# Spreading the first norm over the first projections, halving two modulation groups around two norms, and ranking routed tokens in five products

### What is the reference?

```python
def layer(l, x, c, h0, conv0, S0, pos0):
    mod = silu(c) @ mod_w[l] + mod_b[l]
    sh1, sc1, gt1, sh2, sc2, gt2 = split(mod[:, None, :], 6, axis=-1)
    h = rmsnorm(x, norm1_g[l]) * (1.0 + sc1) + sh1
    u = h @ w_in[l]
    # ... RG-LRU over one half, HGRN2 over the other -> yA, yB, new states
    y = concatenate([yA, yB], axis=-1) @ w_out[l]
    x = x + gt1 * y
    h2 = rmsnorm(x, norm2_g[l]) * (1.0 + sc2) + sh2
    fo = swiglu(h2, ...) if l % 2 == 0 else moe_swiglu(h2, router_w, ...)
    return x + gt2 * fo

def moe_swiglu(h, router, w1, w3, w2):
    topv, topi = top_k(h @ router, 2)
    wts = softmax(topv)
    # out = sum over experts e of gate_e * swiglu(h, w1[e], w3[e], w2[e])
```

### What was edited?

- Two `w_in` slabs are loaded right after the first two modulation slabs, and layer 0's first modulation, shift and column blocks proceed in pairs of chunks between the single modulation slabs.
- The group of four ahead of the dense FFN, and the one ahead of layer 1's `w_in`, are each halved around the mean of squares at that place. Layer 1 keeps one group there instead of two; its other groups move to after blocks 11 and 17 and behind the mean of squares of the state output, and the broadcasts of the sample values 4 to 7 of layer 1 move into its output projection.
- The residual of the first block of the dense FFN's last pair begins when that block is done, not when both are.
- The ranks of all three token tiles are summed by five products instead of nine, rows of the third tile beyond the last token are masked, and the rows of the first lot are chosen from the ranks. The busy products change from 2 and 2 to 1 and 4.
- The activation table for the last lot is loaded at its fifth slab instead of ahead of it, and the gate weights of layer 0 are loaded later.

```diff
             projections(0, 1)
             sp.dma_start(xT[:, :, :], a["x"][:, :, :]).then_inc(s_xT, 16)
-            projections(1, FIRST)
+            projections(1, 2)
+            for j in range(EARLY_SLABS):
+                load(a["w_in"][0, ORDER_SLABS[j]], ("w_in", 0, j))
+            projections(2, FIRST)
...
                 mods[1] += 1
...
+            def project():
+
+                n = mods[0]
+                w = slab()[:, 0:2048].rearrange("p (k n) -> p k n", k=KC)
+                if n >= 2:
+                    pe.wait_ge(s_mev, n - 1)
                 for k in range(KC):
+                    strip = slice(k % 4 * STRIP, (k % 4 + 1) * STRIP)
+                    last = mm(mod_rows(n)[strip, :], cond_flat[:, k * COND:k * COND + STRIP], w[:, k, :],
+                              start=(k < 4), stop=(k >= 4))
+                last.then_inc(used, 1)
+                mods[0] += 1
+
+            def early(pair, blocks):
+
+                for j in blocks:
+                    s, n, _ = SLOT["w_in", 0, j // 2]
+                    pe.wait_ge(full[s], 16 * n)
+                    w = ring[:, s, 0:SLAB].rearrange("p (k n) -> p k n", k=KC)
+                    for k in (2 * pair, 2 * pair + 1):
+                        pe.wait_ge(s_h, k + 1)
+                        last = mm(ps[EARLY_BANKS[j]][:, 0:N], w[:, k, j % 2 * P:(j % 2 + 1) * P], hT[:, k, :],
+                                  start=(k == 0), stop=(k == KC - 1))
+                    if k == KC - 1:
+                        last.then_inc(s_up if j % 2 == 0 else used, 1)
+
+            begun_four = []
+
+            def project_four(g, chunks=range(KC)):
+
+                if chunks[0] == 0:
+                    begun_four[:] = [slab()[:, 0:2048].rearrange("p (k n) -> p k n", k=KC) for _ in range(4)]
+                    pe.wait_ge(s_mev, FIRST + 4 * g)
+                w = begun_four
+                for k in chunks:
                     for j in range(4):
                         last = mm(four_rows[j * STRIP:(j + 1) * STRIP, :], cond_flat[:, k * COND:k * COND + STRIP],
                                   w[j][:, k, :], start=(k == 0), stop=(k == KC - 1))
-                last.then_inc(used, 4)
+                if k == KC - 1:
+                    last.then_inc(used, 4)
 
             def turn_four(g):
 
...
-            project(2)
+            project()
+            project()
+            mean_square(0)
+            turn_rows()
+            turn_rows()
             warm(WARM[1])
-            project(1)
-            mean_square(0)
-            project(FIRST - 3)
+            early(0, (0, 1, 2))
+            project()
             turn_rows()
+            project()
+            project()
+            turn_rows()
+            turn_rows()
+            early(0, (3,))
+            early(1, (0, 1, 2))
+            project()
+            early(1, (3,))
+            turn_rows()
+            project()
+            project()
+            turn_rows()
+            turn_rows()
+            early(2, (0, 1, 2, 3))
+            early(3, (0, 1, 2, 3))
+            for _ in range(EARLY_SLABS):
+                next(uses)
 
...
@@ -725,28 +766,12 @@
 
             def layer(l):
                 for g in BEFORE_IN[l]:
-                    project_four(g)
-                for g in BEFORE_IN[l]:
-                    turn_four(g)
-                early = len(EARLY_BANKS) if l == 0 else 0
-                first = []
-                for j in range(early):
-                    if j % 2 == 0:
-                        first.append(slab()[:, 0:SLAB].rearrange("p (k n) -> p k n", k=KC))
-                    for k in range(EARLY_CHUNKS):
-                        pe.wait_ge(s_h, k + 1)
-                        mm(ps[EARLY_BANKS[j]][:, 0:N], first[j // 2][:, k, j % 2 * P:(j % 2 + 1) * P], hT[:, k, :],
-                           start=(k == 0), stop=False)
-                for j in range(early):
-                    for k in range(EARLY_CHUNKS, KC):
-                        pe.wait_ge(s_h, k + 1)
-                        last = mm(ps[EARLY_BANKS[j]][:, 0:N], first[j // 2][:, k, j % 2 * P:(j % 2 + 1) * P],
-                                  hT[:, k, :], start=False, stop=(k == KC - 1))
-                    last.then_inc(s_up if j % 2 == 0 else used, 1)
-                for j in range(early, U):
...
+                    if j == 1:
+                        for g in BEFORE_IN[l]:
+                            turn_four(g)
...
                 for g in AT_ROOTS[l]:
                     project_four(g)
-                spread_v(4)
+                if l == 0:
+                    spread_v(4)
                 for g in AT_ROOTS[l]:
                     turn_four(g)
-                spread_v(5)
+                if l == 0:
+                    spread_v(5)
 
                 pe.wait_ge(s_y, l + 1)
                 for g in range(4):
@@ -878,11 +908,12 @@
                                       start=(k == 0), stop=(k == KC - 1))
                         if m == 0:
                             last.then_inc(s_wp, 1)
-                            if g == 0:
-                                spread_v(6)
-                                spread_v(7)
+                            for b in SPREAD_AFTER[l].get(c, ()):
+                                spread_v(b)
                         else:
                             last.then_inc(used, 1)
+                            for b in SPREAD_AFTER[l].get(c, ()):
+                                spread_v(b)
                         if l and c >= 2:
                             chunk_logits(c - 2)
...
                 pe.wait_ge(s_vk, NS * (l + 1))
+                if l == 0:
+                    for g in BEFORE_FFN:
+                        project_four(g, range(FOUR_SPLIT))
                 mean_square(2 * l + 1)
                 if l == 0:
                     for g in BEFORE_FFN:
-                        project_four(g)
+                        project_four(g, range(FOUR_SPLIT, KC))
 
             def products(out, x, xl, w, wl, start, stop):
...
@@ -934,6 +968,8 @@
                                  for y in (wH, wL))
                         for m in range(2):
                             ms = slice(m * P, (m + 1) * P)
+                            if m and d == FS - 1:
+                                last.then_inc(s_fd, 1)
                             for k in range(k0, k1):
                                 last = products(ps[(q + 1) % 2 * 4 + m][:, 0:N], w[:, k - k0, ms],
...
                             turn_four(g)
+                for g in BEFORE_IN[1]:
+                    project_four(g, range(FOUR_SPLIT))
                 mean_square(2)
 
...
-                pe.wait_ge(s_lgz, 1)
                 pe.wait_ge(s_msk, 1)
-                m = rt[:, 2]
-                for t in range(3):
-                    o_ = ps[0][0:ROWS[t], t * NE:(t + 1) * NE]
-                    for s in range(t):
-                        mm(o_, ones[:, 0:ROWS[t]], m[:, s, :], start=(s == 0), stop=False)
-                    mm(o_, before[0:ROWS[t], 0:ROWS[t]], m[0:ROWS[t], t, :], start=(t == 0), stop=True)
-                for t in range(3):
-                    last = mm(ps[0][:, 3 * NE:4 * NE], ones[0:ROWS[t], :], m[0:ROWS[t], t, :],
-                              start=(t == 0), stop=(t == 2))
-                last.then_inc(s_rk, 1)
+                m = rt[:, 2].rearrange("p t e -> p (t e)")
+                pos, count = ps[0][:, 0:3 * NE], ps[0][:, 3 * NE:4 * NE]
+                mm(pos, before[:, :], m, start=True, stop=False)
+                mm(count, ones[:, :], m[:, 2 * NE:], start=False, stop=False)
+                mm(ps[0][:, NE:3 * NE], ones[:, :], m[:, 0:2 * NE], start=False, stop=False)
+                mm(ps[0][:, 2 * NE:4 * NE], ones[:, :], m[:, 0:2 * NE], start=False, stop=False)
+                mm(count, ones[:, :], m[:, 0:NE], start=False, stop=True).then_inc(s_rk, 1)
                 turn_tokens(0, 0, range(EARLY_TURNS, 4))
                 turn_tokens(1, 0)
...
                 A(squares[0][:, c, :], xT[:, c, :], ACT.Square).then_inc(s_sq, 1)
...
                     A(hT[:, c, 0:T], hT[:, c, 0:T], ACT.Identity, bias=modT[:, l, 3 * which * KC + c, 0:1])\
                         .then_inc(s_h, 1)
+
+            add_shift(0, 0, (0, 1))
+            mod_row(3)
+            add_shift(0, 0, (2, 3))
+            mod_row(3)
+            add_shift(0, 0, (4, 5))
+            add_shift(0, 0, (6, 7))
 
             def layer(l):
                 if l:
                     act_.wait_ge(s_ms, 3 * l + 1)
                     rsqrt(rs[:, :], ps[NORM_BANK[2 * l]][:, 0:N]).then_inc(s_rs, 1)
-                copy_rows(BEFORE_IN[l][:1])
...
+                dve.wait_ge(s_mtr, 2 * pair + 2)
+                first_mods(pair, 1)
+                shifts_and_scales = first_mods(4 + pair, 1)
+                if pair == KC // 2 - 1:
+                    shifts_and_scales.then_inc(s_mod, 1)
+                    dve.wait_ge(s_mod, 1)
+                else:
```

(159 more changed lines are left out.)

27 lines of the change are left out of this document (8 added, 19 removed).

### What does the profiler show before the change?

How to read it: one execution, slowest core, us unless ns; L and a number is a source line. 1 busy time by engine, 2 the same in 40 slices (tenths; PEclk the granted TensorE clock), 3 DMA queues, 4 the chain that set the end, 5 groups by cost and what they waited for, 6 DMA issues and landing times.

```text
span 1399.0 us, 20553 instructions
## 1 busy us (share of the span) xinstructions
PE 1363.9 (97%) x7880; PEld 1154.1 (82%) x7880; DVE 1028.0 (73%) x1233; ACT 817.4 (58%) x832; POOL 83.1 (6%) x93
## 2 busy tenths in 40 slices
PE   8999999999999998999999999999999999999996
PEld 4888778999988887878888888888888888888885
DVE  5488254555544882469989898898898988988886
ACT  3343444444323345347777777777777777777775
POOL 1000000000000000000020020010010200200401
PEclk8999999999999999989999999999999999999999
DMA  9765495665558721559889999899898998998992
GB/s 391 305 264 211 189 390 209 236 238 202 187 182 333 279 98 52 211 224 336 330 327 422 365 386 424 327 413 421 330 417 357 380 424 333 411 423 321 371 399 106
DMA packets 63400, 427.40 MB, mean 306 GB/s; under 512 B 7337, under 2 KB 7337, under 8 KB 15074
## 3 DMA queue, kind: packets, MB, share of 16 engines
q1 hardware_dynamic: 54880, 397.30, 71.9%
q10 hardware_dynamic: 5202, 17.52, 3.2%
q0 software_dynamic: 3248, 11.63, 2.5%
HBM read 412.61 MB, written 13.88 MB: 305 GB/s over the span
## 4 chain that ended last, share of the span: by engine, by line
PE 89%; DVE 5%; ACT 3%; DMA 2%; issue 1%; SPq 0%; DVEq 0%; ACTq 0%
PE ps L901 22%; PE ps L903 22%; PE ps L902 21%; PE ps L759 7%; PE ps L877 4%; PE ps L641 2%; PE ps L693 2%; DMA ring<-in_mod_w 2%; PE ps L1068 1%; DVE uT L1646 1%; PE ps L738 1%; DVE slab_lo L1923 1%; PE ps L1000 1%; PE ps L705 1%; PE ps L1006 0%
## 5 line engine op out<-in xcount | busy, mean ns | idle before, releaser
L1923 DVE TENSOR_TENSOR slab_lo<-ring,slab_hi 128x2048 fp32r<-128x2048 f32 x264 | 602.9, 2290 | 75.2 <-ACT slab_hi L1418 73.7
L1418 ACT CAST slab_hi<-ring 128x2048 fp32r<-128x2048 f32 x261 | 498.0, 1909 | 132.2 <-PE ps L903 129.1
L901 PE MATMUL ps<-slab_hi,tokens_hi 128*128 128x512 f32 (+1 forms) x768 | 290.9, 379 | 1.7 <-DVE slab_lo L1923 1.7
L903 PE MATMUL ps<-slab_hi,tokens_lo 128*128 128x512 f32 (+1 forms) x768 | 287.3, 374 | 0.0
L902 PE MATMUL ps<-slab_lo,tokens_hi 128*128 128x512 f32 (+1 forms) x768 | 285.8, 372 | 0.0
L901 PEld LDWEIGHTS ps<-slab_hi,tokens_hi 128*128 128x128 f32 x768 | 144.5, 188 | 27.2 <-DVE slab_lo L1923 2.8
L903 PEld LDWEIGHTS ps<-slab_hi,tokens_lo 128*128 128x128 f32 x768 | 144.4, 188 | 26.6
L902 PEld LDWEIGHTS ps<-slab_lo,tokens_hi 128*128 128x128 f32 x768 | 144.5, 188 | 25.1
L759 PE MATMUL ps<-hT,ring 128*128 128x264 f32 x704 | 160.9, 387 | 0.0
L759 PEld LDWEIGHTS ps<-hT,ring 128*128 128x128 f32 x704 | 132.4, 191 | 22.1 <-issue 0.8
L1871 DVE TENSOR_TENSOR slab_lo<-ring,slab_hi 128x2048 fp32r<-128x2048 f32 (+1 forms) x34 | 75.8, 2229 | 89.3 <-ACT slab_hi L1344 89.3
(11 more groups left out here) (395 smaller groups left out, 1734.5 us busy)
## 6 DMA issues: line engine op xcount, KB each, us to landing
ring<-in_moe_w SPq DMA_DIRECT2D x264, 1024.0 KB, 11.5
ring<-in_mod_w SPq DMA_DIRECT2D x48, 1024.0 KB, 8.5
ring<-in_ffn_w SPq DMA_DIRECT2D x30, 1024.0 KB, 5.5
ring<-in_w_in SPq DMA_DIRECT2D x24, 1024.0 KB, 7.9
ring<-in_w_out SPq DMA_DIRECT2D x8, 1024.0 KB, 4.9
S<-in_state_hgrn ACTq DMA_DIRECT2D x2, 2048.0 KB, 8.3
out_new_S_sample<-S ACTq DMA_DIRECT2D x8, 512.0 KB, 8.2
y_rows_hbm<-y_rows ACTq DMA_DIRECT2D x7, 512.0 KB, 8.8
```

What stands on the lines that cost most here:

```text
L901: mm(out, x, w, start=start, stop=False)
L903: return mm(out, xl, w, start=False, stop=stop)
L1418: cp(wH[t % 3][:, :], w).then_inc(s_hi, 1)
L1923: tt(wL[t % 3][:, :], w, wH[t % 3][:, :].bitcast(fp32), ALU.subtract).then_inc(s_lo, 1)
```

### How fast was the old version?

| | before |
|---|---|
| median of three runs | 1398.15 us (1395.69 to 1399.1) |
| profiled execution, its own time | 1400.73 us |
| its span | 1399.0 us |
| PE busy | 1363.9 us (97%) |
| DVE, ACT busy | 1028.0 us, 817.4 us |
| chain that ended last, PE's share | 89% |
| mean granted TensorE clock | 0.986 |
| DMA | 427.40 MB, mean 306 GB/s |
| PE idle before the mean of squares after the dense FFN (L657, `yT`) | 2.1 us |
| PE idle before the mean of squares ahead of the dense FFN (L657, `ar`) | 1.2 us |
| one modulation group of four in layer 1 (L641, x64) | 5.3 us |

### What did the forecast say?

The prediction took TensorE to set the time, busy for 97% of the span, with loads bounding the start. Its terms, 5 + 4 + 1 + 0.5 = 10.5 us less, gave 1387.5 us, range 1382 to 1394.

### Did it help?

New time over old: 0.9882, so faster.

The changed kernel takes 1381.47 us (median of five, 1378.94 to 1386.07) against 1398.4 us (median of five, 1395.69 to 1400.58). The medians are 16.9 us apart. The ratio of the means is 0.9882, with a 95% interval of 0.9858 to 0.9907: about 16.5 us less. The profiled executions have spans of 1379.7 and 1399.0 us, 19.3 us apart, a little more than the medians, since the profiled one of before took 1400.73 us.

What follows compares the result with a forecast made beforehand.

Steps and rivals of the forecast that it cites:

- The start: Layer 0's first blocks: about 16 products instead of 32 behind the last modulation slab, ending at 44 to 45 us; gain 5 us.
- The group behind the means of the state output: Layer 1: a modulation group of four placed there covers the 4.0 us wait for the broadcast copies; gain 4 us.
- The halves around the two means: Halved groups remove waits of 2.1 and 1.2 us but leave only 2.6 us of cover behind; gain 1 us net.
- The routing: Ranking by five products instead of nine and the earlier choice give 1.5 us, about half spent on busy products; counted 0.5.
- waits of several us behind the norms: Strongest way to the other side: thinner cover there, with in-order VectorE and ScalarE stalling slabs at the start, makes it 1400 us.

### Why the prediction named the direction and was too small

The prediction was 1387.5 us, range 1382 to 1394: 10.5 us less, as 5 at the start, 4 behind the means of layer 1's state output, 1 for the halved groups and 0.5 for the routing. Measured were 1381.47 us against 1398.4, 16.9 us less and 0.5 us below the range.

The main cause of the gain is TensorE's clock. Of 16.8 us between the mean spans (1396.9 and 1380.1), 12.0 are clock: span times one less the mean granted clock fell from 20.0 to 8.0 us. What would be left at full clock fell only from 1376.8 to 1372.1 us. The split is arithmetic on recorded clocks, over 15 executions of one kernel (16.7 to 22.4 us lost) and five of the other (4.1 to 11.1 us). With the start of the change alone 5.4 us less clock was lost, and with all but the start 8.1 us. It counts a low clock during a wait as lost too, so the share is a bound from above: in the two traces, TensorE's busy time fell by 12.8 us and its idle time by 6.5.

The step that failed: the sum was made of waits and products alone, and no term was for the clock, which gave 12.0 us. The window from 25 to 30 us that it used showed a clock of 0.78, and the table of before a mean of 0.986, which is 20 us lost over the span; both stood in the rows and went into no term. Rows at half clock were read as if they were the price of the work: 21 products of the start in 11.88 us are 0.57 us each, against the 0.445 us that the sum used for the new order. That the number came so near is in part luck: at full clock the change gives 4.7 us, less than half of the 10.5 that the sum made of waits and products, and the clock more than made up for it. Term by term:

- **The start, forecast 5 us, from the loads that it fills and half the products behind the last slab.** Alone it gives 3.8 us (ratio 0.9973, interval 0.9958 to 0.9987), and that is clock: 5.4 us less lost, while at full clock it costs 1.5 us. With the clock up behind 20 us, the first ordinary block starts at 43.5 us, close to the 44 to 45 forecast, and in the traces with a short loss of clock at 46.0; the old start gives 49.8 at half clock and 46.1 when the clock stays up. The forecast compared the new start at full clock with the old one at half. It had the last modulation slab wait for its load, to be used at 34.5 us. With the clock up the slab was used at 34.4 us, but the load did not hold it: TensorE waited for no load behind 30 us, and its own order of work set the time.
- **The group behind the means of the state output, forecast 4 us.** The wait fell from 4.0 to 1.0 us, and the stretch from the means to the output projection from 13.93 to 8.09 us. Two things were missed: the moved group ran in 3.66 instead of 5.35 us, as the clock was not low there, and broadcasts moved into the output projection, which took 1.0 us more. Net 4.9 us, of which 1.7 are clock.
- **A wait that was not counted at all.** In layer 1 TensorE waited 2.3 us for the operand of a level product, after 32 instructions of the input projection, and then ran it at half clock (3.68 us for 2.05). Moving a modulation group after block 17 covers that wait. With only the groups of layer 1 moved, this place gave 4 us, and the groups as a whole 5.8 us up to the output projection (4.1 us with its first block, which then ran at half clock). The sum had no term for this move.
- **The halves around the two means, forecast 1 us.** They are worth nothing: with both groups put back whole, the stretch ahead of the dense FFN is 0.74 us shorter and the one ahead of layer 1 is 0.23 us longer. The sum took half a group as 2.6 us of cover, half of a row at half clock (5.3 us); at full clock it took 1.93 us. A mean of squares has a wait on either side of it, and half a group in front only moves cover from one to the other.
- **The routing, forecast 0.5 us net.** It gave 3.56 us. Ranks and transposes took 7.67 us before (607.29 to 614.96) and 3.36 us after (592.80 to 596.16). The sum took 1 us off for the busy products (its own words say half of 1.5); in truth they earn more than that: with them put back from one and four to two and two, the stretch is 2.1 us longer and the transposes take 4.72 us instead of 2.49. Over all traces, two and two lost 1.7 to 5.1 us of clock in the routing, one and four 0 to 1.7. The earlier choice of rows was seen to matter only with the clock up: there, with the old choice, TensorE waited 2.0 us for it.

What the prediction named as the strongest way to be wrong, waits of several us behind the norms, was real in kind (1.9 and 1.2 us) and small in size.

In the Trainium skill, the page "TensorE: Matmul & The Clock Gate", Part 1, says that "the default state is throttled, and activity releases the throttle" and that the clock has two states. The traces agree on the two: from 600 to 616 us in the kernel before, read in windows of 0.5 us, only the window of the fall (0.61) and the one of the return (0.65) show anything but 1.00 or 0.50. The same part tells of a clock lost while TensorE has nothing to do. Here it was also lost with TensorE all but fully busy in the records: in the routing of the kernel before it fell at about 604.8 us, behind a wait of 0.2 us, and stayed at 0.50 for 10 us, through two useless products, the ranks of 8 columns and the 21 transposes. So a busy record is not enough to bring it back; why it stayed low here is not shown.

```profile
600.00:605.00 5.00, 4.72 (x41) 3.54 (x42) 4.86 (x15) 2.45 (x6) 0.00 (x0) 0.96 0.98 375
605.00:610.00 5.00, 4.87 (x22) 3.83 (x22) 3.92 (x19) 2.20 (x6) 0.00 (x0) 0.50 1.00 416
610.00:615.00 5.00, 5.00 (x24) 4.11 (x24) 4.00 (x22) 2.98 (x5) 0.00 (x0) 0.51 0.62 262
```

What stays open: where the clock falls differs from one execution to the next, even in the same code (the means of layer 0's state output, identical in both kernels, took 3.63 us before and 2.05 after). So of the 12 us no fixed amount can be given to each place; only the start (5.4 us) and the rest (8.1 us) are measured apart over several executions. With useless products put into the waits of the kernel before, and nothing rearranged, the mean clock rose little (lost clock 17.2 for 20.3 us, 8.3 to 22.5 in single executions) and the time at full clock grew by 4.4 us, ratio 1.0014; 2.0 us of that may be the new wait for the choice of rows. Why they raise the clock so much less than the rearrangement was not tried further.

### What carries over to other kernels?

Read the granted clock beside every stretch in which TensorE is busy, and take no price from a row at half clock. A wait can cost more than itself, by the work that then runs at half clock: here a wait of 2.3 us cost 4. Fill gaps with real work before useless products: 18 useless ones in the longest waits, with the busy products of the routing at one and four, brought no time (ratio 1.0014). At one place useless work did pay: two more products right ahead of the ranks and one less before them saved 2.1 us, with 21 transposes to follow. Compare mean clocks over several executions, since one trace shows the clock falling at places that another does not.

### What did the runs show of the hardware?

- The same wait does not always cost clock. After a wait of 2.28 us in the kernel before, 1.7 us of clock were lost before it was back at 1.00. After a wait of 1.95 us ahead of the dense FFN the clock did not fall in the changed kernel, and 1.7 us were lost behind the same wait in the changed kernel with two and two busy products and in the one with the old start. A wait of 2.15 us ahead of the mean behind the dense FFN went with a loss of 1.7 us in the trace of the useless products, and with none in the kernel before and in that with the start alone.
- In the kernel before, 0.50 lasted from about 28 to 38 us with TensorE idle for only 0.3 us: 24 products of 264 columns took 13.37 us, against 10.95 us at full clock.
- Executions of one kernel differ by their clock almost alone: 28 executions of the kernel before have spans of 1393.5 to 1400.1 us, and span times mean clock lies between 1375.4 and 1379.7 us; two of them, 1394.0 us at 0.988 and 1400.1 us at 0.984, give 1377.3 and 1377.7.
